# Another order of TensorE's work in each turn of an expert loop

**Profile.** One profiled execution on the slowest core, in us unless ns is written; L12 is line 12 of the kernel. 1 busy time (PEld: TensorE's weight loads), 2 busy tenths in 40 slices (PEclk: granted clock), 3 DMA queues, 4 the chain that ended last, 5 costly groups with the idle time before them and its releaser, 6 DMA issues.

```text
span 1320.9 us, 16859 instructions
## 1 busy us (share of the span) xinstructions
PE 1264.1 (96%) x5957; PEld 582.7 (44%) x5958; DVE 551.6 (42%) x1232; ACT 178.1 (13%) x378; POOL 12.6 (1%) x31
## 2 busy tenths in 40 slices
PE   5999999999999999999899999999999999899997
PEld 4867867788653333333333333333333333233332
DVE  3344686332254344433433443334344343334344
ACT  2102323330020110001100000001000111001002
POOL 0000000110000000000000000000000000000000
PEclk9999999999999999999999999999999999999999
DMA  9967666337659999999999999999999999799994
GB/s 355 326 230 280 237 208 205 115 128 305 255 217 410 428 429 429 429 429 428 428 428 428 429 429 428 429 429 427 404 429 429 429 427 428 294 430 429 429 429 209
DMA packets 59182, 477.53 MB, mean 362 GB/s; under 512 B 4991, under 2 KB 5076, under 8 KB 32532
## 3 DMA queue, kind: packets, MB, share of 16 engines
q1 hardware_dynamic: 58852, 476.11, 87.6%
q10 hardware_dynamic: 304, 1.06, 0.2%
HBM read 476.10 MB, written 1.05 MB: 361 GB/s over the span
## 4 chain that ended last, share of the span: by engine, by line
PE 74%; DMA 18%; DVE 5%; issue 2%; ACT 1%; DVEq 0%; ACTq 0%; SPq 0%
PE bank L1737 24%; DMA down_ring<-in_w_down 17%; PE bank L1776 15%; PE bank L1373 11%; PE bank L1563 4%; PE bank L1725 3%; PE bank L1703 3%; PE bank L1462 2%; PE bank L1408 2%; PE bank L1619 2%; PE bank L1695 2%; DVE scratch L1208 1%; DVE scratch L1206 1%; DMA xres<-in_x 1%; PE bank L1806 1%
## 5 line engine op out<-in xcount | busy, mean ns | idle before, releaser
L1737 PE MATMUL bank<-gu_ring,scratch 128*64 128x512 f32 x2048 | 459.3, 595 | 0.4 <-DVE scratch L1133 0.4
L1737 PEld LDWEIGHTS bank<-gu_ring,scratch 128*64 128x64 f32 x2048 | 143.5, 137 | 283.2 <-issue 282.9
L1776 PE MATMUL bank<-down_ring,scratch 128*64 128x512 f32 x1024 | 235.5, 602 | 24.1 <-DMA down_ring<-in_w_down 18.8
L1373 PE MATMUL bank<-gu_ring 128*128 128x256 f32 x640 | 143.8, 381 | 0.0
L1776 PEld LDWEIGHTS bank<-down_ring,scratch 128*64 128x64 f32 x1024 | 71.2, 137 | 146.3 <-issue 133.5
L1373 PEld LDWEIGHTS bank<-gu_ring 128*128 128x128 f32 x640 | 119.8, 190 | 20.3 <-issue 4.0
L1196 DVE TENSOR_TENSOR scratch<-bank,bgu 128x512 f32<-128x512 f32 x32 | 22.1, 691 | 219.1 <-PE bank L1703 219.1
L734 ACT ACTIVATE scratch<-bank 128x512 f32<-128x512 f32 x32 | 19.1, 597 | 686.1 <-PE bank L1737 686.1
L1164 DVE TENSOR_TENSOR xres<-xres,bank 128x512 f32<-128x512 f32 x132 | 81.9, 682 | 57.6 <-PE bank L1725 57.6
L1703 PEld LDWEIGHTS bank<-ident,scratch 128*128 128x128 f32 x392 | 41.1, 140 | 80.2 <-issue 26.7
L1132 DVE TENSOR_TENSOR scratch<-bank,a 128x256 f32<-128x256 f32 x66 | 27.8, 421 | 115.0 <-PE bank L1703 115.0
(11 more groups left out here) (271 smaller groups left out, 841.4 us busy)
## 6 DMA issues: line engine op xcount, KB each, us to landing
gu_ring<-in_w_gu SPq DMA_DIRECT2D x128, 2048.0 KB, 24.1
down_ring<-in_w_down SPq DMA_DIRECT2D x64, 2048.0 KB, 17.3
gu_ring<-in_w_in SPq DMA_DIRECT2D x32, 1024.0 KB, 8.9
gu_ring<-in_w_ada SPq DMA_DIRECT2D x16, 1024.0 KB, 7.0
down_ring<-in_w_ada SPq DMA_DIRECT2D x8, 512.0 KB, 10.7
gu_ring<-in_w_ada SPq DMA_DIRECT2D x8, 512.0 KB, 11.7
gu_ring<-in_w_pa SPq DMA_DIRECT2D x4, 1024.0 KB, 6.4
gu_ring<-in_w_pb SPq DMA_DIRECT2D x4, 1024.0 KB, 6.2
```

The source lines that it names most:

```text
L1373: last = M(dst[:, b * T:(b + 1) * T], group_chunk(group, kt // 4)[:, kt % 4, cols], hT[:, kt, :], start=kt == 0, stop=kt == KT - 1)
L1737: last = M(bank[f // 2][64 * a:64 * a + 64, :], xT[:, kt % 4, kt // 4, :], gu_ring[:, 8 * half + kt, f * 512:(f + 1) * 512], start=kt == 0 ...
L1776: last = M(bank[7][64 * a:64 * a + 64, :], act_sb[:, kt % 4, kt // 4, :], down_ring[:, kt // 2, (kt % 2) * D + a * 512:(kt % 2) * D + (a + ...
```

**Timings so far.**

| what | before |
|---|---|
| median of three runs | 1322.68 us |
| the profiled execution: its own time, its span | 1322.67 us, 1320.9 us |
| busy TensorE | 1264.1 us (96% of the span) |
| busy VectorE | 551.6 us (42%) |
| busy ScalarE | 178.1 us (13%) |
| moved by DMA | 477.53 MB, mean 362 GB/s |

**Reference program.**

```python
logits = (t @ router_w + router_b).astype(jnp.float32)       # t: 256 x 1024
top_val, top_idx = lax.top_k(logits, TOP_K)                  # 4 of 32
gates = jax.nn.softmax(top_val, axis=-1)
...
gu = xe @ w_gu[eid] + b_gu[eid]                              # w_gu: 32 x 1024 x 2048
g, u = jnp.split(gu, 2, axis=-1)
g = jnp.minimum(g, SWIGLU_LIMIT)
u = jnp.clip(u, -SWIGLU_LIMIT, SWIGLU_LIMIT)
act = (u + 1.0) * (g * jax.nn.sigmoid(SWIGLU_ALPHA * g))
return act @ w_down[eid] + b_down[eid]                       # w_down: 32 x 1024 x 1024
...
y = (yb.reshape(n_slots, d).astype(jnp.float32) * slot_w[:, None]).astype(t.dtype)
out = jax.ops.segment_sum(y, slot_tok, num_segments=n + 1)[:n]
```

**Modification.** TensorE's `give` moves from the start of gate/up to a place behind the further passes and ahead of the down products, and it writes to banks 0, 1, 2 and 4 instead of 4 to 7. It waits for `passes_over`, which VectorE signals with a small memset behind its own activation and its own further passes. Both halves of `take` stand ahead of the transposes of u, and `take_transposed` stands behind `way_back` instead of inside the down products. VectorE's `add_given` goes behind its `take`, ScalarE's `copy_back` behind its further passes and behind the `give` that still reads `back`. The further passes use banks 1 and 3 instead of 5 and 6.

```diff
+        GIVEN = (0, 1, 2, 4)
...
             def copy_back(item):
 
                 act.wait_ge(back_done, item + 2)
+                if not isinstance(item, int):
+                    act.wait_ge(given_done, item * 4 + 4)
...
                 copy_taken(item + 1)
+                further_passes(act, item, count, further)
                 copy_back(item)
-                further_passes(act, item, count, further)
...
                 pick(item + 1)
-                add_given(item - 1)
                 count = further_count(dve, item)
...
                 further_passes(dve, item, count, lambda b, k: further(item, b, k))
+                V.memset(small[:, 5:6], 0.0).then_inc(passes_over, 1)
                 take(item + 1)
+                add_given(item - 1)
...
                 pe.wait_ge(y_ready, item + 2)
                 pe.wait_ge(back_ready, item + 2)
+                if not isinstance(item, int):
+                    pe.wait_ge(passes_over, item + 2)
                 for n in range(4):
...
-                    M(bank[4 + n][:, :], back[rows_, tt * P:(tt + 1) * P], y_sb[rows_, :], start=True, stop=True
+                    M(bank[GIVEN[n]][:, :], back[rows_, tt * P:(tt + 1) * P], y_sb[rows_, :], start=True, stop=True
                       ).then_inc(given_done, 1)
...
                 pe.wait_ge(xTe_ready, item + 1)
+                pe.wait_ge(given_added, item * 4 + 1)
...
-                    if kt == 1:
-                        give(item - 1)
                 gate_up(KT - 3, (2, 3))
                 pe.wait_ge(raw_ready, item * 2 + 1)
                 transposes(2, g_raw).then_inc(gT_done, 1)
                 gate_up(KT - 2, (2, 3))
                 gate_up(KT - 1, (2, 3))
-                pe.wait_ge(given_added, item * 4 + 4)
-                take(item + 1, (0,))
+                take(item + 1)
                 pe.wait_ge(raw_ready, item * 2 + 2)
                 transposes(3, u_raw).then_inc(uT_done, 1)
-                take(item + 1, (1,))
                 way_back(item)
+                take_transposed(item + 1)
                 further_passes(pe, item, count, lambda b, k: further(item, half, fills, k))
+                give(item - 1)
                 for kt in range(KT):
-                    if kt == KT // 2:
-                        take_transposed(item + 1)
                     if kt % (KT // 2) == 0:
                         pe.wait_ge(act_ready, item * 2 + (1 + 2 * kt // KT))
```

More of the change, by code:

```diff
@@ L324, in build @@
         f_mark = sem("f_mark")
+        passes_over = sem("passes_over")
         out_ready = sem("out_ready")
@@ L747, in further @@
                 act.wait_ge(f_back_done, k + 1)
-                A(f_back, bank[5][:, 0:T], ACT.Copy).then_inc(f_back_ready, 1)
+                A(f_back, bank[1][:, 0:T], ACT.Copy).then_inc(f_back_ready, 1)
                 act.wait_ge(f_gu_done, k + 2)
@@ L768, in _ @@
                 tt, half = n // 2, slice(n % 2 * 512, (n % 2 + 1) * 512)
-                act.wait_ge(given_added, NE * 4 + n + 1)
+                act.wait_ge(given_added, NE * 4 + n + 2)
                 A(xn[:, 1, half] if tt else scratch[:, half], xres[:, tt, half], ACT.Square, accum_out=osq[:, n:n + 1]
@@ L1152, in _ @@
             take(0)
+            V.memset(small[:, 4:5], 0.0).then_inc(given_added, 1)
             dve.wait_ge(bdown_in, 32)
@@ L1163, in add_given @@
                     dve.wait_ge(given_done, item * 4 + (n + 5))
-                    V.tensor_tensor(xres[:, tt, cols], xres[:, tt, cols], bank[4 + n][:, :], ALU.add
+                    V.tensor_tensor(xres[:, tt, cols], xres[:, tt, cols], bank[GIVEN[n]][:, :], ALU.add
                                     ).then_inc(given_added, 1)
@@ L1230, in by_quarters @@
                     return t.rearrange("p (q c) -> p c q", c=2).unsqueeze(3).to_broadcast([P, 2, 4, FCAP])
-                taken = bank[6][:, 0:KT * FCAP].rearrange("p (c q s) -> p c q s", c=2, q=4)
+                taken = bank[3][:, 0:KT * FCAP].rearrange("p (c q s) -> p c q s", c=2, q=4)
                 raw = bank[2][:, :].rearrange("p (j f s) -> p j f s", j=4, f=4)
@@ L1791, in further @@
                 last.then_inc(f_taken, 1)
+                pe.wait_ge(f_mark, k + 1)
                 pe.wait_ge(f_gated, (expert + k) * 2 + 2)
-                pe.wait_ge(back_ready, expert + 2)
+                pe.wait_ge(raw_ready, expert * 2 + 2)
                 for tt in range(TT):
-                    last = nc.tensor.transpose(bank[5][:, tt * P:(tt + 1) * P],
+                    last = nc.tensor.transpose(bank[1][:, tt * P:(tt + 1) * P],
                                                f_gates[:, tt, :, :].rearrange("p a s -> p (a s)"), ident[:])
@@ L1798, in further @@
                 pe.wait_ge(f_xraw, k + 1)
+                pe.wait_ge(act_ready, expert * 2 + 2)
                 for c in range(2):
-                    last = nc.tensor.transpose(bank[6][:, c * P:(c + 1) * P], f_x[:, c * P:(c + 1) * P], ident[:])
+                    last = nc.tensor.transpose(bank[3][:, c * P:(c + 1) * P], f_x[:, c * P:(c + 1) * P], ident[:])
                 last.then_inc(f_takenT, 1)
-                pe.wait_ge(f_mark, k + 1)
                 pe.wait_ge(f_xT_ready, k + 1)
```

**Effect.** Change in run time: +4.3%.

The changed kernel takes 1379.16 us, the median of four runs (1376.57 to 1382.72), against 1323.14 us for the kernel before in the same series. The ratio is 1.043, with a 95% interval of 1.0406 to 1.0453. The profiled execution has a span of 1376.1 us instead of 1320.9 us, and its mean granted TensorE clock is 0.97 instead of 0.996.

The account below looks back on a forecast made before the run. The prediction took the expert loop as bound in turns by TensorE and the weight transfers. About 48 us for 32 experts, less 19 of waits, plus 3 once, made about 32 us more: 1354 us, range 1341 to 1365.

Parts of the forecast that it names:

- The direct cost per expert: In the expert loop: 1.0 + 1.1 - 0.6, about 1.5 us more per expert, 48 us for 32.
- The way from the transposes of u through VectorE to the next matmul: Ahead of the product back: waiting for both activation halves adds 1.0 us of VectorE, and the mark about 0.1 us.
- the transposes of the selected rows: Four transposes, about 0.6 us, move from the middle of the down products into the wait for VectorE's mark and are hidden.
- The second half of the selection: Next expert's row selection, some 0.9 to 1.1 us, now ahead of the transposes of u instead of in the shadow behind.
- The product back to tokens only changes place: 1.92 us before and after: In the expert loop: the moved product back takes 1.92 us in both places, so the move adds nothing to its time.
- The waits for transfers are swallowed first: At the down weights: a slower TensorE eats up its waits for transfers first, so 18.8 us come off.
- About 3 us once for the further pass: At the further passes that run: VectorE's last additions come ahead of the mark, adding some 3 us once.
- The other way, an expert that grows by only 0.5 us and stays inside the waits: Activation chain starts earlier, shadowed work fits; 16 us vanish in 18.8 us of waits; about 1320 us; no separate chance given.

**Why the prediction was right on the direction and wrong on the size.**

The prediction forecast 1354 us (1341 to 1365), slower; measured were 1379.16 us. The main cause of the slowdown is the wait of the product back for VectorE's mark, which acts twice: it leaves TensorE idle for 1.95 us in nearly every expert, and behind this gap TensorE's clock falls to 1.2 GHz in 21 of 32 experts. With the idle time filled by throwaway products and nothing else changed, the kernel took 1340.85 us; with the mark and its wait taken out it took 1331.1 us.

**The direct cost per expert: right in kind, too large in size.** The prediction reckoned 1.5 us per expert. A turn in which the clock held went from 27.37 to 28.50 us, so 1.13 us. The chain of waits gives the parts. The way from the transposes of u through VectorE to the next matmul, put 1.1 us longer, grows from 1.55 to 2.71 us, and the transposes of the selected rows take 0.59 us off (put at 0.6): both right. The second half of the selection, put at 1.0 us, adds 0.86 us (1.72 against 0.86): it had been read from a record of 1.08 us, which overlaps its neighbour. And the unbroken runs of gate/up and down products are some 0.3 us shorter, which the prediction put at nothing. By itself this step forecasts too much: with the clock kept by the throwaway products the kernel took 1340.85 us, not 1354. The direction was thus right for the reason that the prediction gave, and the two errors in size work against each other.

**"The product back to tokens only changes place: 1.92 us before and after": this step failed.** It was priced at the clock of its old place, inside gate/up, where TensorE never paused. Behind a 1.95 us gap it takes 2.44 to 3.79 us in 21 of 32 experts, and in some of them the first down products are slow too. A turn with the lower clock takes 30.15 us instead of 28.50, and the one behind the further pass (a second, smaller pass for the one expert that more than 64 tokens chose) takes 31.14 us. So 20 turns of 1.65 us and one of 2.64 us, 35.6 us, are missing in the sum. The trace shows the granted clock at 1.00 during the wait, 0.65 and 0.50 during the product back, and 1.00 again when gate/up begins. The Trainium skill (TensorE: Matmul & The Clock Gate, What's actually happening) says that "the default state is throttled, and activity releases the throttle"; by that rule the clock is a matter of what TensorE did before. The trace agrees: with five 128-column products in the gap, 0.75 us of idle time remained, the clock stayed at 1.00, and the time fell by 38 us.

The kernel before had shown this cost once. In its chain the second half of the down products of one turn takes 5.35 us behind a wait of 1.92 us, and 3.67 us in the turn before:

```profile
840.96 3.67 PE bank L1776 x16
844.64 25.54 DMA down_ring<-in_w_down
870.32 5.35 PE bank L1776 x16
```

Its granted clock was 1.00 up to 870.3 us and 0.50 from 872 to 873 us.

**The waits for transfers are swallowed first: right.** The 18.8 us that TensorE had waited for down weights went to nothing in the changed kernel.

**About 3 us once for the further pass: right in kind, and nearer 2 us.** The prediction had no row for this figure. The turn with the pass went from 50.91 us (1098.03 to 1148.94) to 54.13 us (1121.61 to 1175.74), so 3.2 us, and without the direct cost of 1.13 us 2.1 us remain. TensorE stands idle 4.20 us ahead of the product back there. VectorE's last addition ends at 1173.16; its mark follows only at 1175.57, and in between the chain shows only the pass's own mark (0.04 us) and steps of VectorE's sequencer.

**The sum with the sizes measured:** 32 x 1.13 = 36.2, plus 35.6 for the clock, less 18.8, plus 2.1, makes 55.1 us; the spans differ by 1376.1 - 1320.9 = 55.2 us. That it closes so well is partly chance: ten turns of the kernel before, from 585.42 to 879.03 us, were 19.9 us longer together than ten of 27.37 us, and with 19.9 in place of 18.8 the sum is 54.0 us.

**The other way, an expert that grows by only 0.5 us and stays inside the waits:** it did not come about with the mark, but the order of the selections alone does it. Both selection halves ahead of the transposes of u, the product back left in gate/up, cost 0.12 us a turn, and that kernel took 1323.53 us, 1.0018 of the kernel before.

What stays open: mostly one turn in three is spared, and no run here shows what picks it. In the changed kernel some 1.4 us of transposes stand right ahead of the gap, and no run separates their part from that of the gap. That a faster turn would have helped is not shown either: without the mark the turn is 26.48 us, shorter than before, and the kernel is still 1.0086 of the time before, with waits for the weights (28.2 us for down, 9.7 us for gate/up), a transfer of down weights that starts some 6 us later behind the further pass, and a clock that falls near the end. What each of these is worth was not tested.

**What to carry to other kernels.**

When work moves to another place in TensorE's order, price it there at the clock of that place: look at how long TensorE stands idle just ahead of it. Here a gap of 1.95 us in each turn cost 35.6 us in clock, beside 36.2 us of longer path; a few throwaway matmuls in it are a cheap test, and they returned 38 us. Look in the trace before, too, for a group of matmuls that is slower behind a wait than elsewhere. And a signal that is needed only for a rare branch (the further passes, one in this run) should be waited for inside that branch, not in every turn: without the mark in every turn the kernel took 1331.1 us instead of 1379.16.

**What was not expected of the hardware.**

The cost of the gap depends on more than its being there. In the kernel before, TensorE also paused in each turn of the transfer-bound stretch, for 1.38 us ahead of the first down products and 0.74 us ahead of the second half, and the granted clock between 600 and 800 us was 1.00. With a single gap of 1.95 us in the changed kernel it was 0.97 and 0.95 over the same two stretches of 100 us. The two gaps of the kernel before add up to more idle time per turn (2.12 us) than the one of the kernel after. In the one later turn in which the kernel before waited for weights only ahead of the second half, for 1.92 us, its clock did fall.

The timeline of the kernel before, down products of one turn in the stretch from 600 to 800 us:

```profile
659.74 3.65 PE L1776 MATMUL bank<-down_ring,scratch 128*64 128x512 f32 x16 [1.38 <-DMA down_ring<-in_w_down]
...
664.73 3.65 PE L1776 MATMUL bank<-down_ring,scratch 128*64 128x512 f32 x16 [0.74 <-DMA down_ring<-in_w_down]
```

Nor does the length of one gap settle it alone. With the mark and its wait taken out, twelve gate/up products kept their speed behind a wait of 2.00 us, though 1.92 us had been enough for a fall in the kernel before; in the next turn, behind 2.10 us, they did not (timeline of that kernel):

```profile
1046.03 2.80 PE L1744 MATMUL bank<-gu_ring,scratch 128*64 128x512 f32 x12 [2.00 <-DMA gu_ring<-in_w_gu]
...
1075.40 4.46 PE L1744 MATMUL bank<-gu_ring,scratch 128*64 128x512 f32 x12 [2.10 <-DMA gu_ring<-in_w_gu]
```
